# Rotary positions in a decoder step: halves of 32 rows exchanged by SyncE's DMAs instead of a permutation on TensorE

## The chip, the cores and the metric

The kernel runs on one core of one Trainium2 chip. The metric is the device time of one execution in microseconds, median of three runs. Besides the runs there is one profiled execution; its times, too, are in microseconds from the start of its span.

## What is computed

A step of a two-layer decoder for a prompt of 512 tokens and for eight samples of one new token each, 520 token columns in all. Layer 0 mixes tokens with a gated unit, layer 1 with latent attention; both are followed by a gated MLP with a short causal convolution. Everything is fp32. The change touches only the rotary part of layer 1: the 64 rotary numbers of the shared key and of each of the 8 query heads.

```python
def rope(x, pos):
    half = QK_ROPE // 2                                   # 32
    inv = 1.0 / (ROPE_THETA ** (jnp.arange(half) / half))
    ang = pos[:, None] * inv[None, :]
    cos, sin = jnp.cos(ang), jnp.sin(ang)
    x1, x2 = x[..., :half], x[..., half:]
    return concatenate([x1 * cos - x2 * sin, x2 * cos + x1 * sin], axis=-1)

kv  = rms_norm(h, kv_in_g) @ w_dkv                        # 256 latent + 64 rotary
ckv, kr = rms_norm(kv[..., :256], kv_g), rope(kv[..., 256:], pos)
cq  = rms_norm(h2 @ w_dq, q_g)                            # 512
q   = (cq @ w_uq).reshape(n, t, 8, 128 + 64)              # 128 plain, 64 rotary per head
q_pe = rope(q[..., 128:], pos)
```

## The kernel before

Features lie on the 128 partitions, the 520 tokens along the free axis. Each fp32 product is made of three products on rounded parts: weights and inputs are split into a high and a low part (float32r), and TensorE adds high x high, high x low and low x high in PSUM (`product`, line 702). The weights stream from HBM in units of 128 x 1024 numbers through four stages of `ws`; SyncE issues the loads in unit order. ScalarE copies a stage into the high part `wh` (`split`, line 1349), VectorE subtracts to get the low part `wl` (line 1806), and `w_low` counts the units that are ready. A load of unit n waits for the low part of unit n - 4 (`free`), a copy of a unit for the end of an earlier one (`slot_free`).

Every engine runs its own instruction list in order; semaphores tie them together. The order around the change is written out by hand:

- Units 124 to 126 give the latent keys `kvr` and the rotary key rows `krr`. The rotary rows stand twice on the partitions, as 64 + 64. Units 127 to 130 (`U_DQ`) give the query latent `cqr`; ScalarE squares it and makes its high part `cqh`, VectorE the low part `cql`. `rms("cq")` sums the squares on TensorE (lines 821 and 824), ScalarE makes the reciprocal root `r2`, first the logarithm (line 1373), then the exponential (line 1375).
- Units 131 to 136 (`U_UQ`) hold w_uq, two output tiles each: twelve tiles t = 0 to 11, each 24 matmuls (4 steps, 3 products, 2 halves of the tokens). Tiles 0 to 3 are the rotary rows of two heads each, tiles 4 to 11 the plain rows of one head each. Two PSUM slots take turns, so tile t waits until VectorE has emptied tile t - 2 (`evac_uq`; `q_tile`, line 2164) into `qrr` or `qn`.
- A rotation needs each row's partner, 32 partitions away. TensorE gets it by multiplying with a signed permutation matrix `perm` (line 1038 for the keys, `turn_q`, line 1052, for the query's four tiles, after tiles 4 to 7). fp32 matmuls show as two records each, so four for one rotation. VectorE's `rotate` then multiplies the permuted rows in PSUM with the sine (line 2151), the raw rows with the cosine (line 2152) and adds (line 2154). In VectorE's list the keys' rotation stands ahead of tile 0, the query's rotation j behind tile j + 5.
- Between tiles 10 and 11 TensorE transposes w_uk (line 1081, 16 matmuls), and waits for the rotations because they share PSUM banks.
- GpSimd gathers cached pages for the samples by indirect DMA (line 648): once the keys' rotation is done, pages of groups 0 and 1 (16 KB and 4 KB runs of 128 partitions), then group 2's latents; the rest after tile 11.
- Behind tile 11 come small matmuls that pick the sample columns (lines 1144, 1151), a transpose (line 1159), the samples' own scores (line 1171) and the expansion of the latent keys (line 1135). VectorE transposes gathered pages (`turn_keys`, line 2187) for the scores (line 1096). SyncE next loads w_o, after the last of these scores.

Of the kernel before, what the change touches and what calls it, by code (L numbers as in the profile page):

```python
# [7 lines left out]
ALU = mybir.AluOpType  # L8
# [6 lines left out]
P = 128  # L15
# [59 lines left out]
SSB = {n: sum(2 if m in ON_PE + HALVED else 1 for m, _, _ in GROUPS_SQ[:i]) for i, (n, _, _) in enumerate(GROUPS_SQ)}  # L75

K_SELH = 4 * P + 2 * T + NS
K_GRP = K_SELH + H
K_SELT = K_GRP + GRP  # L80
K_SUB = K_SELT + P
# [33 lines left out]
def constants():  # L115

    c = np.zeros((P, CONST_COLS), np.float32)
    c[:, 0:P] = np.eye(P, dtype=np.float32)
    half = ROPE // 2  # L120
    for m in range(P):
        d = m % ROPE

        c[m + half if d < half else m - half, P + m] = -1.0 if d < half else 1.0
    c[:, 2 * P:3 * P] = np.where(np.arange(P)[None, :] <= np.arange(P)[:, None], 0.0, 1e30)
    inv = np.float32(1.0) / (np.float32(10000.0) ** (np.arange(half, dtype=np.float32) / np.float32(half)))
    pos = np.concatenate([np.arange(SEQ), np.full(NS, PAST)]).astype(np.float32)
    ang = (pos[None, :] * inv[:, None]).astype(np.float32)
    c[:, 3 * P:3 * P + T] = np.tile(np.cos(ang), (4, 1))
    c[:, 3 * P + T:3 * P + 2 * T] = np.tile(np.sin(ang), (4, 1))  # L130
    for r in range(NS * H):
        c[r, 3 * P + 2 * T + r // H] = 1.0
    c[:, 3 * P + 2 * T + NS:4 * P + 2 * T + NS] = np.arange(P)[:, None] <= np.arange(P)[None, :]
    p = np.arange(P)
    c[:, K_SELH:K_SELH + H] = p[:, None] % 32 == np.arange(H)[None, :]
    c[:, K_GRP:K_GRP + GRP] = p[:, None] // 32 == np.arange(GRP)[None, :]
    c[:, K_SELT:K_SELT + P] = p[:, None] == p[None, :] % H
    c[:, K_SEL8:K_SEL8 + H] = p[:, None] % H == np.arange(H)[None, :]
    c[:, K_SELO:K_SELO + H] = p[:, None] % 32 == H * (p[:, None] // 32) + np.arange(H)[None, :]
    c[:, K_SUB] = p // NPG  # L140
    return c
# [46 lines left out]
def trunk(nc, a, outs):  # L188
    ctx = ExitStack()
    with ctx:  # L190
# [36 lines left out]
        tmp_base = top[0]  # L227
        sq, sqa, ut = sb("sq", [2, T]), sb("sqa", [T]), sb("ut", [2, T])
        arena = top[0]
        ident, perm = cst[:, 0:P], cst[:, P:2 * P]  # L230
        cmask = cst[:, 2 * P:3 * P]
        cos, sin = cst[:, 3 * P:3 * P + T], cst[:, 3 * P + T:3 * P + 2 * T]
        own = cst[:, 3 * P + 2 * T:3 * P + 2 * T + NS]
        keep = cst[:, 3 * P + 2 * T + NS:4 * P + 2 * T + NS]
        selh, grp = cst[:, K_SELH:K_SELH + H], cst[:, K_GRP:K_GRP + GRP]
        selt = cst[0:H, K_SELT:K_SELT + P]
        sel8, selo = cst[:, K_SEL8:K_SEL8 + H], cst[:, K_SELO:K_SELO + H]
# [99 lines left out]
        def S(name):  # L337
            return ctx.enter_context(nc.semaphore(name))
# [28 lines left out]
            "evac_up", "state_in", "tails", "conv_step", "conv_done", "gelu_done", "prod_done", "acth_ready", "actl_ready"))  # L367
        csT_done, csn_ready, csn_sent, m_ready = S("csT_done"), S("csn_ready"), S("csn_sent"), S("m_ready")

        evac_kv, evac_dq, evac_uq, rotk_done, rotk_step, ck_step, ckt_ready = (S(n) for n in (  # L370
            "evac_kv", "evac_dq", "evac_uq", "rotk_done", "rotk_step", "ck_step", "ckt_ready"))
        cqh_ready, cql_ready, rotq_done, rotq_step = (S(n) for n in (
            "cqh_ready", "cql_ready", "rotq_done", "rotq_step"))
        ql_read, qlT_done, ols_ready, olpT_done, oss_ready, osT_done, own_low, narrow_clear = (S(n) for n in (
            "ql_read", "qlT_done", "ols_ready", "olpT_done", "oss_ready", "osT_done", "own_low", "narrow_clear"))
        ukT_done, ukt_ready, ql_done, qsel_done, qz_clear, qz_v, qz_a, qown_ready, so_done, so_ready, sn_done, sn_ready, zpad = (S(n) for n in (
# [6 lines left out]
        okn_sent = [S(f"okn_sent{i}") for i in range(4)]  # L383
        pT_done, pts_ready, pv_done, osn_ready, olp_done, olT_ready, os_done, os_ready = (S(n) for n in (
            "pT_done", "pts_ready", "pv_done", "osn_ready", "olp_done", "olT_ready", "os_done", "os_ready"))
        s_done, s_masked, s_max, s_neg, p_exp, p_rec, p_norm, ppT_done, ppt_ready, ov_done, o_ready = (S(n) for n in (
            "s_done", "s_masked", "s_max", "s_neg", "p_exp", "p_rec", "p_norm", "ppT_done", "ppt_ready", "ov_done", "o_ready"))
        oh_ready, ol_ready, uq_half = S("oh_ready"), S("ol_ready"), S("uq_half")
        yT_done, y_ready, ys_ready = S("yT_done"), S("y_ready"), S("ys_ready")

# [83 lines left out]
        def _(sp):  # L474
# [59 lines left out]
            for t in range(3):  # L534
                n = U_KV + t
                free(n)
                if t < 2:
                    put(n, n % STAGES, w_dkv[:, t * P:(t + 1) * P], KD)
                else:

                    for c in range(2):
                        dst = ws[:, n % STAGES, :].rearrange("p (k c) -> p k c", c=P)[:, :, c * ROPE:(c + 1) * ROPE]
                        sp.dma_start(dst, w_dkv[:, CL:CL + ROPE].rearrange("(k p) c -> p k c", p=P)).then_inc(
                            d_stage[n % STAGES], 16)
            for t in range(KQ):
                n = U_DQ + t
                free(n)
                put(n, n % STAGES, w_dq[:, t * P:(t + 1) * P], KD)
            for j in range(6):
                n = U_UQ + j  # L550
                free(n)
                for e in range(2):
                    if j >= 2:
                        col = (2 * (j - 2) + e) * (NOPE + ROPE)
                        put(n, n % STAGES, w_uq[:, col:col + NOPE], KQ, off=e * KQ * P)
                    else:
                        for hh in range(2):
                            col = (4 * j + 2 * e + hh) * (NOPE + ROPE) + NOPE
                            dst = ws[:, n % STAGES, e * KQ * P:(e + 1) * KQ * P].rearrange("p (k c) -> p k c", c=P)
                            sp.dma_start(dst[:, :, hh * ROPE:(hh + 1) * ROPE],  # L560
                                         w_uq[:, col:col + ROPE].rearrange("(k p) c -> p k c", p=P)).then_inc(
                                d_stage[n % STAGES], 16)

            sp.wait_ge(ch_done, CHUNKS * NS)
            for t in range(KD):
# [127 lines left out]
        def _(pe):  # L693
# [339 lines left out]
                if t == 0:  # L1033
                    rms("kv")

            pe.wait_ge(evac_kv, 3)
            for b in range(2):
                mm = pe.matmul(psum[:, 4 + b, 0:HB], perm, krr[:, b * HB:(b + 1) * HB], start=True, stop=True)
            mm.then_inc(rotk_done, 1)
            rms("cq")  # L1040

            def turn_q(t):

                pe.wait_ge(evac_uq, t + 1)
                if t == 0:
                    pe.wait_ge(rotk_step, 2)
                elif t == 1:
                    pe.wait_ge(ln_done, SSB["cq"] + 1)
                else:
                    pe.wait_ge(rotq_step, 2 * t - 2)  # L1050
                for b in range(2):
                    mm = pe.matmul(psum[:, 4 + 2 * (t % 2) + b, 0:HB], perm, qrr[:, t, b * HB:(b + 1) * HB], start=True, stop=True)
                mm.then_inc(rotq_done, 1)

            for t in range(12):
                n = U_UQ + t // 2
                if t == 0:
                    pe.wait_ge(evac_dq, 3)
                elif t == 1:
                    pe.wait_ge(evac_dq, 4)  # L1060
                else:
                    pe.wait_ge(evac_uq, t - 1)
                slot = (7 + t) % 2
                pe.wait_ge(w_low, n + 1)
                for k in range(KQ):
                    if t == 0:
                        pe.wait_ge(cql_ready, k + 1)
                    mm = product(n, slot, weight_slot(n), k, (t % 2) * KQ + k, cqh, cql, k == 0, k == KQ - 1)
                if t % 2:
                    mm.then_inc(mm_done, 1)  # L1070
                else:
                    mm.then_inc(uq_half, 1)
                if 4 <= t < 8:
                    turn_q(t - 4)
                if t == 10:

                    pe.wait_ge(d_uk, 16)
                    pe.wait_ge(rotq_step, 8)
                    for h in range(H):
                        for c in range(KC):  # L1080
                            mm = pe.transpose(psum[:, 4 + h // 2, (h % 2) * CL + c * P:(h % 2) * CL + (c + 1) * P], uk[:, c, h * P:(h + 1) * P], ident)
                        if h % 2:
                            mm.then_inc(ukT_done, 1)
# [717 lines left out]
        def _(dve):  # L1801
# [343 lines left out]
                if t < KQ - 2:  # L2145
                    ahead_static(U_DQ + t + 1)

            def rotate(dst, raw_, rot, tmp, done, step, n):

                dve.wait_ge(done, n + 1)  # L2150
                dve.tensor_tensor(halves(tmp), rot, halves(sin), ALU.mult)
                dve.tensor_tensor(dst, raw_, cos, ALU.mult).then_inc(step, 1)
                dve.wait_ge(step, 2 * n + 1)
                dve.tensor_tensor(dst, dst, tmp, ALU.add).then_inc(step, 1)

            rotate(krt[:, :], krr[:, :], psum[:, 4:6, 0:HB], ut[:, 0, :], rotk_done, rotk_step, 0)
            dve.wait_ge(r_ready, SSB["cq"] + 1)
            def q_tile(t):
                if t % 2:
# [11 lines left out]
            for t in range(12):  # L2171
                q_tile(t)
                if 5 <= t < 9:
                    j = t - 5
                    wait(dve, rotq_step, 2 * j - 2)
                    rotate(qr[:, j, :], qrr[:, j, :], psum[:, 4 + 2 * (j % 2):6 + 2 * (j % 2), 0:HB], ut[:, j % 2, :], rotq_done, rotq_step, j)

            def turn_keys(s, c):
# [215 lines left out]
```

## Time and profile before

| | us |
|---|---|
| median of 3 runs | 1407.5 (1407.42 to 1407.6) |
| profiled execution, its own time | 1416.75 |
| its span, first to last instruction | 1414.8 |
| TensorE busy in the span | 1379.7 (98%) |
| VectorE busy | 890.3 (63%) |
| ScalarE busy | 538.7 (38%) |
| GpSimd busy | 176.3 (12%) |
| mean granted TensorE clock | 0.999 |

The page lists busy time by engine, DMA by queue, the chain of work that ended last and the costliest groups of instructions. In the timeline a row has start, duration, engine, source line, operation, output and inputs, and in brackets the idle time of the engine before it with what ended it.
### The profile page before, as it was taken

The page shows a single profiled execution, that of the slowest core. Times are in us where ns is not written, and L with a number is a line of the kernel's source. Part 1 is how long each engine was busy: PE and PEld are TensorE (multiplying, and loading weights), DVE is VectorE, ACT ScalarE, POOL GpSimd, SP SyncE. Part 2 cuts the span into 40 slices and gives each one's busy share as a digit, 9 for nine tenths or more (in the row PEclk, how much of TensorE's full clock was granted, in tenths as well). Part 3 has the DMA queues.
Part 4 walks back from the last instruction along what each step waited for, and adds up shares of the span by engine and source line. Part 5 has one row for each costly group of instructions (what it writes and reads, how often), then busy time and mean ns, then how long its engine had stood idle before and what let it go on. Part 6 is the DMA issues. An engine that isn't in the chain of part 4 may idle for free.

```text
span 1414.8 us, 30499 instructions
## 1 busy us (share of the span) xinstructions
PE 1379.7 (98%) x11819; PEld 1302.3 (92%) x11819; DVE 890.3 (63%) x1516; ACT 538.7 (38%) x881; POOL 176.3 (12%) x339
## 2 busy tenths in 40 slices
PE   8999999999999999999999889999999999999998
PEld 7999999999999999999989845458999999999997
DVE  4544665327888888733375577574678888884334
ACT  5535444236322222233374222444643222223334
POOL 2000000000222222110001110100021223221000
PEclk9999999999999999999999999999999999999999
DMA  8432222332333332233334464301323333323322
GB/s 235 112 89 75 76 74 76 91 90 75 91 89 92 97 93 85 66 95 95 105 89 146 179 253 158 101 1 46 90 61 103 89 89 89 92 77 91 94 86 76
DMA packets 224443, 138.22 MB, mean 98 GB/s; under 512 B 12711, under 2 KB 220743, under 8 KB 223329
## 3 DMA queue, kind: packets, MB, share of 16 engines
q1 hardware_dynamic: 219688, 112.38, 27.6%
q0 software_dynamic: 4512, 24.69, 4.6%
q8 instruction: 53, 0.87, 0.3%
q14 instruction: 22, 0.17, 0.0%
q10 hardware_dynamic: 168, 0.11, 0.0%
HBM read 133.84 MB, written 3.67 MB: 97 GB/s over the span
## 4 chain that ended last, share of the span: by engine, by line
PE 91%; DVE 4%; ACT 2%; issue 2%; DMA 0%; another core or an unknown queue 0%; ACTq 0%; DVEq 0%
PE psum L702 79%; PE psum L1135 2%; DVE kt L2187 1%; PE psum L1267 1%; PE psum L1292 1%; PE psum L1096 1%; PE psum L899 1%; PE psum L1118 1%; PE psum L1270 1%; PE psum L1281 0%; PE psum L885 0%; PE psum L837 0%; DMA xs<-in_x_prompt 0%; ACT wh L1349 0%; DVE wl L1806 0%
## 5 line engine op out<-in xcount | busy, mean ns | idle before, releaser
L1806 DVE TENSOR_TENSOR wl<-ws,wh 128x1024 fp32r<-128x1024 f32 x211 | 258.4, 1225 | 310.5 <-ACT wh L1352 174.6
L702 PE MATMUL psum<-xh,wh 128*128 128x260 f32 x2000 | 409.0, 284 | 3.2 <-DVE xl L1825 1.8
L702 PE MATMUL psum<-xh,wl 128*128 128x260 f32 x2000 | 406.3, 283 | 0.0
L702 PE MATMUL psum<-xl,wh 128*128 128x260 f32 x2000 | 405.5, 283 | 0.0
L702 PEld LDWEIGHTS psum<-xh,wh 128*128 128x128 f32 x2000 | 310.4, 189 | 4.6 <-issue 2.2
L702 PEld LDWEIGHTS psum<-xh,wl 128*128 128x128 f32 x2000 | 310.1, 189 | 0.0
L702 PEld LDWEIGHTS psum<-xl,wh 128*128 128x128 f32 x2000 | 309.5, 189 | 0.0
L1352 ACT ACTIVATE wh<-ws 128x1024 fp32r<-128x1024 f32 x144 | 152.0, 1056 | 297.8 <-PE psum L702 297.8
L702 PE MATMUL psum<-acth,wh 128*128 128x260 f32 x704 | 147.5, 284 | 0.6 <-DVE wl L1806 0.6
L702 PE MATMUL psum<-acth,wl 128*128 128x260 f32 x704 | 146.1, 282 | 0.0
L702 PE MATMUL psum<-actl,wh 128*128 128x260 f32 x704 | 145.9, 282 | 0.0
L1349 ACT ACTIVATE wh<-ws 128x1024 fp32r<-128x1024 f32 x67 | 70.9, 1058 | 145.0 <-PE psum L702 140.6
L702 PEld LDWEIGHTS psum<-acth,wh 128*128 128x128 f32 x704 | 110.3, 188 | 1.3 <-DVE wl L1806 1.0
L702 PEld LDWEIGHTS psum<-actl,wh 128*128 128x128 f32 x704 | 110.5, 188 | 0.1
L702 PEld LDWEIGHTS psum<-acth,wl 128*128 128x128 f32 x704 | 110.3, 188 | 0.0
L1591 ACT ACTIVATE cc<-cc 128x536 f32<-128x536 f32 x44 | 28.7, 653 | 161.3 <-DVE cc L2068 161.3
L608 POOL COPY cs<-ab 128x2 f32 (+1 forms) x88 | 44.2, 502 | 347.0 <-DVE ab L2049 347.0
L2065 DVE SCALAR_TENSOR_TENSOR cc<-ab,pt,cc 128x536 f32<-128x536 f32 x88 | 68.3, 777 | 12.2 <-DVE cc L2063 6.1
L2068 DVE SCALAR_TENSOR_TENSOR cc<-ab,pt,cc 128x536 f32<-128x536 f32 x88 | 68.4, 777 | 12.1 <-DVE cc L2065 4.7
L2047 DVE TENSOR_TENSOR ab<-psum,r 128x260 f32<-128x260 f32 x88 | 37.5, 427 | 33.4 <-PE psum L702 22.4
L702 PE MATMUL psum<-ush,wh 128*128 128x260 f32 x256 | 54.6, 284 | 0.0
L702 PE MATMUL psum<-ush,wl 128*128 128x260 f32 x256 | 54.1, 283 | 0.0
(311 smaller groups left out, 1841.6 us busy)
## 6 DMA issues: line engine op xcount, KB each, us to landing
ws<-in_w_up SPq DMA_DIRECT2D x88, 512.0 KB, 3.8
ws<-in_w_in_a SPq DMA_DIRECT2D x32, 512.0 KB, 4.2
ws<-in_w_down SPq DMA_DIRECT2D x30, 384.0 KB, 3.3
ws<-in_w_down SPq DMA_DIRECT2D x28, 320.0 KB, 3.1
ws<-in_w_out_a SPq DMA_DIRECT2D x16, 512.0 KB, 3.9
ws<-in_w_o SPq DMA_DIRECT2D x8, 512.0 KB, 4.4
xn<-in_x_prompt SPq DMA_DIRECT2D x4, 512.0 KB, 7.7
ws<-in_w_dq SPq DMA_DIRECT2D x4, 512.0 KB, 6.5
```

What stands on the lines that cost most here:

```text
L608: pool.tensor_copy(cs[:, 0:2, bass.ds(f, 1)].rearrange("p k o -> p (k o)"), ab[:, u % 2, SEQ:SEQ + 2])
L702: mm = pe.matmul(psum[:, 2 * slot + b, 0:HB], w, r[:, k, b * HB:(b + 1) * HB], start=st, stop=en)
L899: mm = pe.matmul(psum[:, 5, c * P:(c + 1) * P], vn[:, c, :], wmt[:, bass.ds(g, 1), :].rearrange("p o t -> p (o t)"), start=True, stop=True)
L1096: mm = pe.matmul(psum[32 * g:32 * g + 32, s % 2, 0:P], qz[:, 2 * c + e, s, :], kt[:, n % KRING, e, g * P:(g + 1) * P], start=(c == 0 and e ...
L1135: mm = pe.matmul(psum[:, 4 + g % 4, :], lw, r, start=(c == 0), stop=(c == KC - 1))
L1349: act.activation(weights(n)[0], ws[:, slot4, :], ACT.Copy).then_inc(w_high, 1)
L1352: act.activation(wh[:, slot2, :], ws[:, slot4, :], ACT.Copy).then_inc(w_high, 1)
L1591: act.activation(cc[:, 0, :], cc[:, 0, :], ACT.Gelu_apprx_tanh).then_inc(gelu_done, 1)
L1806: dve.tensor_tensor(low_, ws[:, slot4, :], f32(high), ALU.subtract).then_inc(w_low, 1)
L2047: dve.tensor_tensor(ab[:, b, 2:2 + HB], a_b[:, 0, 0:HB], r1[:, 0:HB], ALU.mult)
L2065: dve.scalar_tensor_tensor(out=cc[:, b, :], in0=ab[:, b, 1:1 + CW_], scalar=w[1], in1=cc[:, b, :], op0=ALU.mult, op1=ALU.add)\
L2068: dve.scalar_tensor_tensor(out=cc[:, b, :], in0=ab[:, b, 2:2 + CW_], scalar=w[2], in1=cc[:, b, :], op0=ALU.mult, op1=ALU.add)\
```

## The change

The permutation matmuls go. SyncE copies each tile's rows within SBUF with four DMAs of 32 rows, so that each block of 32 changes place with its neighbour: for the keys from `krr` to `krt`, ahead of the loads of unit 133; for the query from `qrr` to `qr`, four times four DMAs, behind all loads of w_uq. Each tile has a semaphore of its own, which reaches 64 when its four DMAs have landed, and `rotate` waits for that. The sign moves into the sine table; `rotate` multiplies the exchanged rows with the sine in place, the raw rows with the cosine into a temporary, and adds. `rms("cq")` moves from ahead of tile 0 to ahead of the last of its four steps. The transposes of w_uk no longer wait for the rotations, but for ScalarE's logarithm of "cq", which reads the same banks. The mask `keep` takes the columns of `perm` in the table of constants.

```diff
-    for m in range(P):
-        d = m % ROPE
-
-        c[m + half if d < half else m - half, P + m] = -1.0 if d < half else 1.0
+    c[:, P:2 * P] = np.arange(P)[:, None] <= np.arange(P)[None, :]
...
-    c[:, 3 * P + T:3 * P + 2 * T] = np.tile(np.sin(ang), (4, 1))
+    c[:, 3 * P + T:3 * P + 2 * T] = np.tile(np.sin(ang), (4, 1)) * np.where(np.arange(P) % ROPE < half, -1, 1)[:, None]
...
@@ SyncE
+            def swap_halves(dst, src, sent):
+
+                for lo in range(0, P, ROPE // 2):
+                    sp.dma_start(dst[lo:lo + ROPE // 2, :], src[lo ^ (ROPE // 2):(lo ^ (ROPE // 2)) + ROPE // 2, :]).then_inc(sent, 16)
+
...
             for j in range(6):
                 n = U_UQ + j
                 free(n)
+                if j == 2:
+                    sp.wait_ge(evac_kv, 3)
+                    swap_halves(krt, krr, d_swapk)
...
+
+            for t in range(4):
+                sp.wait_ge(evac_uq, t + 1)
+                swap_halves(qr[:, t, :], qrr[:, t, :], d_swapq[t])
@@ TensorE
-            pe.wait_ge(evac_kv, 3)
-            for b in range(2):
-                mm = pe.matmul(psum[:, 4 + b, 0:HB], perm, krr[:, b * HB:(b + 1) * HB], start=True, stop=True)
-            mm.then_inc(rotk_done, 1)
-            rms("cq")
-
-            def turn_q(t):
-
-                pe.wait_ge(evac_uq, t + 1)
-                if t == 0:
-                    pe.wait_ge(rotk_step, 2)
-                elif t == 1:
-                    pe.wait_ge(ln_done, SSB["cq"] + 1)
-                else:
-                    pe.wait_ge(rotq_step, 2 * t - 2)
-                for b in range(2):
-                    mm = pe.matmul(psum[:, 4 + 2 * (t % 2) + b, 0:HB], perm, qrr[:, t, b * HB:(b + 1) * HB], start=True, stop=True)
-                mm.then_inc(rotq_done, 1)
-
...
                 for k in range(KQ):
                     if t == 0:
+                        if k == KQ - 1:
+                            rms("cq")
                         pe.wait_ge(cql_ready, k + 1)
...
-                if 4 <= t < 8:
-                    turn_q(t - 4)
                 if t == 10:
 
                     pe.wait_ge(d_uk, 16)
-                    pe.wait_ge(rotq_step, 8)
+                    pe.wait_ge(ln_done, SSB["cq"] + 1)
@@ VectorE
-            def rotate(dst, raw_, rot, tmp, done, step, n):
-
-                dve.wait_ge(done, n + 1)
-                dve.tensor_tensor(halves(tmp), rot, halves(sin), ALU.mult)
-                dve.tensor_tensor(dst, raw_, cos, ALU.mult).then_inc(step, 1)
+            def rotate(dst, raw_, tmp, sem, value, step, n):
+
+                dve.wait_ge(sem, value)
+                dve.tensor_tensor(dst, dst, sin, ALU.mult)
+                dve.tensor_tensor(tmp, raw_, cos, ALU.mult).then_inc(step, 1)
                 dve.wait_ge(step, 2 * n + 1)
                 dve.tensor_tensor(dst, dst, tmp, ALU.add).then_inc(step, 1)
...
                     wait(dve, rotq_step, 2 * j - 2)
-                    rotate(qr[:, j, :], qrr[:, j, :], psum[:, 4 + 2 * (j % 2):6 + 2 * (j % 2), 0:HB], ut[:, j % 2, :], rotq_done, rotq_step, j)
+                    rotate(qr[:, j, :], qrr[:, j, :], ut[:, j % 2, :], d_swapq[j], 64, rotq_step, j)
```

## Rows read from the trace of the kernel before

**Rows 1.** The page, part 4: shares of the chain that ended last, by engine.
```profile
PE 91%; DVE 4%; ACT 2%; issue 2%; DMA 0%; another core or an unknown queue 0%; ACTq 0%; DVEq 0%
```

**Rows 2.** The chain in order of time, 735 to 830: start, duration, what.
```profile
764.91 0.88 PE psum L1038 x4
...
766.66 0.88 PE psum L824 x4
767.54 14.41 PE psum L702 x120
781.95 0.88 PE psum L1052 x4
...
790.22 1.11 PE psum L1052 x4
...
795.09 8.64 PE psum L702 x72
803.74 1.75 PE psum L1081 x16
805.48 2.91 PE psum L702 x24
```

**Rows 3.** Timeline of VectorE: start, duration, line, operation, idle time before it.
```profile
767.64 0.69 DVE L2151 TENSOR_TENSOR ut<-psum,cst 128x520 f32<-128x520 f32 x1
...
795.40 1.23 DVE L1806 TENSOR_TENSOR wl<-ws,wh 128x1024 fp32r<-128x1024 f32 x1 [0.45 <-ACT wh L1349]
796.54 0.69 DVE L2151 TENSOR_TENSOR ut<-psum,cst 128x520 f32<-128x520 f32 x1
...
798.50 0.69 DVE L2164 SCALAR_TENSOR_TENSOR qn<-psum,r 128x520 f32<-128x520 f32 x1
799.11 0.69 DVE L2151 TENSOR_TENSOR ut<-psum,cst 128x520 f32<-128x520 f32 x1
```

**Rows 4.** Timeline of ScalarE in the same stretch.
```profile
768.25 0.69 ACT L1373 ACTIVATE r<-psum,eps 128x520 f32<-128x520 f32 x1
...
769.52 1.04 ACT L1349 ACTIVATE wh<-ws 128x1024 fp32r<-128x1024 f32 x1
...
794.31 1.06 ACT L1349 ACTIVATE wh<-ws 128x1024 fp32r<-128x1024 f32 x1 [7.45 <-PE psum L702]
```

**Rows 5.** SyncE's transfers: two timeline rows, and line 560's issues (ns min/median/max, first to last).
```profile
748.29 0.92 SPq L481 DMA_DIRECT2D ws<-in_w_uq  x2
...
772.40 1.19 SPq L481 DMA_DIRECT2D ws<-in_w_uq  x2
...
L560 SPq DMA_DIRECT2D ws<-in_w_uq x8: 368/507/509, 733.3 to 747.0; - x8
```

**Rows 6.** Time to landing: line 560's eight, and the last w_uq load (773 to 774).
```profile
DMA to landing us min/median/max: 2.4/2.7/2.7
...
ws<-in_w_uq SPq DMA_DIRECT2D x1, 256.0 KB, 21.2
```

**Rows 7.** DMA by queue (packets, MB, share of 16 engines): 782 to 784, then 790 to 792.
```profile
q0 software_dynamic: 54, 0.88, 103.5%
q1 hardware_dynamic: 54, 0.03, 4.6%
...
q0 software_dynamic: 40, 0.41, 48.9%
q1 hardware_dynamic: 393, 0.20, 32.6%
```

**Rows 8.** TensorE by microsecond: window, length, busy, granted clock, DMA share, GB/s; its wait before.
```profile
815.00:816.00 1.00, 0.34 (x4) 0.87 0.87 344
816.00:817.00 1.00, 1.00 (x6) 0.50 1.12 344
...
819.00:820.00 1.00, 1.00 (x3) 0.93 1.01 389
...
PE psum L1171 <- DVE qown L2204: 4.0, 1, 4.0
```

More of the change, by code:

```diff
@@ L75 @@
 SSB = {n: sum(2 if m in ON_PE + HALVED else 1 for m, _, _ in GROUPS_SQ[:i]) for i, (n, _, _) in enumerate(GROUPS_SQ)}
-K_SELH = 4 * P + 2 * T + NS
+K_SELH = 3 * P + 2 * T + NS
 K_GRP = K_SELH + H
@@ L129, in constants @@
     c[:, 3 * P:3 * P + T] = np.tile(np.cos(ang), (4, 1))
-    c[:, 3 * P + T:3 * P + 2 * T] = np.tile(np.sin(ang), (4, 1))
+    c[:, 3 * P + T:3 * P + 2 * T] = np.tile(np.sin(ang), (4, 1)) * np.where(np.arange(P) % ROPE < half, -1, 1)[:, None]
     for r in range(NS * H):
         c[r, 3 * P + 2 * T + r // H] = 1.0
-    c[:, 3 * P + 2 * T + NS:4 * P + 2 * T + NS] = np.arange(P)[:, None] <= np.arange(P)[None, :]
     p = np.arange(P)
@@ L229, in trunk @@
         arena = top[0]
-        ident, perm = cst[:, 0:P], cst[:, P:2 * P]
+        ident, keep = cst[:, 0:P], cst[:, P:2 * P]
         cmask = cst[:, 2 * P:3 * P]
@@ L233, in trunk @@
         own = cst[:, 3 * P + 2 * T:3 * P + 2 * T + NS]
-        keep = cst[:, 3 * P + 2 * T + NS:4 * P + 2 * T + NS]
         selh, grp = cst[:, K_SELH:K_SELH + H], cst[:, K_GRP:K_GRP + GRP]
@@ L368, in trunk @@
         csT_done, csn_ready, csn_sent, m_ready = S("csT_done"), S("csn_ready"), S("csn_sent"), S("m_ready")
[L370 to L373, printed above, removed]
+        evac_kv, evac_dq, evac_uq, d_swapk, rotk_step, ckt_ready = (S(n) for n in (
+            "evac_kv", "evac_dq", "evac_uq", "d_swapk", "rotk_step", "ckt_ready"))
+        cqh_ready, cql_ready, rotq_step = (S(n) for n in ("cqh_ready", "cql_ready", "rotq_step"))
+        d_swapq = [S(f"d_swapq{i}") for i in range(4)]
         ql_read, qlT_done, ols_ready, olpT_done, oss_ready, osT_done, own_low, narrow_clear = (S(n) for n in (
@@ L385, in trunk @@
             "pT_done", "pts_ready", "pv_done", "osn_ready", "olp_done", "olT_ready", "os_done", "os_ready"))
-        s_done, s_masked, s_max, s_neg, p_exp, p_rec, p_norm, ppT_done, ppt_ready, ov_done, o_ready = (S(n) for n in (
-            "s_done", "s_masked", "s_max", "s_neg", "p_exp", "p_rec", "p_norm", "ppT_done", "ppt_ready", "ov_done", "o_ready"))
+        s_done, s_masked, s_max, p_exp, p_rec, p_norm, ppT_done, ppt_ready, ov_done, o_ready = (S(n) for n in (
+            "s_done", "s_masked", "s_max", "p_exp", "p_rec", "p_norm", "ppT_done", "ppt_ready", "ov_done", "o_ready"))
         oh_ready, ol_ready, uq_half = S("oh_ready"), S("ol_ready"), S("uq_half")
@@ L2146, in _ @@
                     ahead_static(U_DQ + t + 1)
-            def rotate(dst, raw_, rot, tmp, done, step, n):
-                dve.wait_ge(done, n + 1)
-                dve.tensor_tensor(halves(tmp), rot, halves(sin), ALU.mult)
-                dve.tensor_tensor(dst, raw_, cos, ALU.mult).then_inc(step, 1)
+            def rotate(dst, raw_, tmp, sem, value, step, n):
+                dve.wait_ge(sem, value)
+                dve.tensor_tensor(dst, dst, sin, ALU.mult)
+                dve.tensor_tensor(tmp, raw_, cos, ALU.mult).then_inc(step, 1)
                 dve.wait_ge(step, 2 * n + 1)
                 dve.tensor_tensor(dst, dst, tmp, ALU.add).then_inc(step, 1)
-            rotate(krt[:, :], krr[:, :], psum[:, 4:6, 0:HB], ut[:, 0, :], rotk_done, rotk_step, 0)
+            rotate(krt[:, :], krr[:, :], ut[:, 0, :], d_swapk, 64, rotk_step, 0)
             dve.wait_ge(r_ready, SSB["cq"] + 1)
```

## Prediction

> **What bounds the kernel now.** I read the page first: TensorE carries 91% of the chain that ended last, all other engines together 6% [rows 1]. So a TensorE instruction that goes should shorten the run, unless something else becomes late in that place. I then read the chain in order of time around the rotation [rows 2]. The rotation of the keys is 0.88 us in it; of the query's rotations the first is quoted with 0.88 and the third with 1.11 us, between products of 24 matmuls; 120 matmuls, five products, take 14.41 us, so a product is 2.88 us. I call the twelve query products 0 to 11, and the VectorE instructions that empty their PSUM (line 2164) evictions 0 to 11. Product t starts only after eviction t-2, and product 11 is also behind the transposes of line 1081, 1.75 us. It ends at 808.39 (805.48 + 2.91), the point at which I compare. The work behind it is issued by waits on it (the last GpSimd gathers, the memsets, the transposed keys), so what product 11 gains or loses I carry to the end of the kernel in full.
>
> **What goes.** Five rotations on TensorE, 5 x 0.88 = 4.4 us (the fourth is 0.88 as well, and the second, which the chain passes by, is four matmuls like them), and the wait of rotation 2 for VectorE. That one starts at 790.22, while product 6 would have ended at 781.95 + 0.88 + 2.88 + 0.88 + 2.88 = 789.47: 0.75 us. Together 5.15 us of TensorE's path. VectorE keeps three passes for a rotation, from 796.54 to 798.50, where the next eviction starts: 1.96 us [rows 3]. Only the operands change, one of them from PSUM to SBUF; for fp32 rows of 520 elements both take 0.69 to 0.70 us there, so I cost it at zero. The new constants, with the sign folded into the sine, shrink one early load by 64 KB, which nothing waits for at that point: zero.
>
> **What moves.** The sum of squares for "cq" (lines 821 and 824, 0.88 us each, one of them quoted [rows 2]) moves behind three quarters of product 0. Product 0 now starts at 764.91, the sum stands from 767.07 to 768.83, product 0 ends at 769.55 and product 1 at 772.43. But ScalarE's logarithm now waits for 768.83 instead of starting at 768.25 after its table load. From its start to the weight copy are 1.27 us, from a copy's start to VectorE's low part 1.09, and that takes 1.23 [rows 3, 4]: 768.87 + 3.59, the weights of product 2 are ready near 772.5. That is TensorE's own time, so it costs about 0.1 us. Products 2 to 7 follow without a gap, and product 7 ends at 772.5 + 6 x 2.88 = 789.8. Before, product 8 started at 795.09. TensorE is 5.3 us ahead there.
>
> **What is added.** Four transfers of 32 rows of 2080 bytes for the keys and sixteen for the queries, all issued by SyncE. The keys' four stand in front of a weight load issued at 748.3 [rows 5], which ScalarE copies only after the weights of product 2, begun at 769.52 [rows 4]. An issue takes 0.37 to 0.51 us [rows 5], so four cost up to 2 us against 20 us of slack; and they land near 753 by the 2.7 us of a load on quiet engines [rows 6], well before VectorE turns the keys at 767.64 [rows 3]. Zero. The SyncE waits for evictions 1 to 4 hold up nothing: the next thing queued behind them is the first load of w_o, which waits for the last scores of the sample group.
>
> The queries' sixteen are the dispute. The exchange of tile 0 can be issued once SyncE has issued the last w_uq load (772.40 to 773.59 [rows 5]) and eviction 0 has ended, hence about 773.6 to 775.4; that of tile 3 about 779.8 to 781.5. Beside them GpSimd's gathers run (the software queue): they take 103.5% of the 16 engines' time between 782 and 784 and still 48.9% between 790 and 792 [rows 7]. The same trace shows what a SyncE transfer gets there. The second part of that last w_uq load took 21.2 us from its issue near 772.8, so it landed at 794.0, where eight others of w_uq, half as large, took 2.4 to 2.7 us on quiet engines [rows 6]. The packet counts tell why: between 782 and 784 the SyncE queue got 54 packets against the gathers' 54, one for one, though theirs have 16 KB and these 512 bytes; between 790 and 792, when the gathers ran out, it got 393 [rows 7]. (The Trainium skill, "DMA: Bandwidth & Descriptors", section "Queues, rings and completion order", says that an engine takes packets from its queues in turn and consumes one queue in ring order; the 54 to 54 agrees.) The exchanges are issued on the same queue behind that load. I therefore take them to move after it.
>
> How long they move themselves no row shows. From below: 8 packets an engine and tile at 2080 bytes, by the gathers' rate (0.88 MB in 2 us on 16 engines is 28 GB/s each), is 0.6 us a tile. From above: a fresh landing of 2.7 us. I take the near one, 0.7 us, because they stream behind a queue that is already draining: tile 0 lands at 794.7 (bounds 793.0, if the slow last packets of the load don't share its engines, and 796.7), the others within 3 us more.
>
> **Who waits.** VectorE stands in program order: eviction 5, low weights, rotation 0, eviction 6. Product 5 now ends at 784.0, the copy follows near 784.5 and the low weights end at 786.9; there rotation 0 would start without the wait. It now starts at 794.7; 1.96 us later, at 796.7, eviction 6 starts and ends at 797.4. Product 8 needs it, so TensorE idles from 789.8 to 797.4, 7.6 us, and starts 2.35 us later than before. VectorE goes on from 797.3: rotation 1 (1.96), eviction 7 (0.61 to the next start), the low weights of the late load (1.14), rotation 2 (1.96) [rows 3]; eviction 8 starts at 803.0 and ends at 803.7. Product 10 needs that; products 8 and 9 end at 803.2. Then 803.7 + 2.88 + 1.75 + 2.88 = 811.2 for product 11: 2.8 us late.
>
> **The clock.** After 4.0 us in which TensorE idled ahead of line 1171 the granted clock reads 0.87, 0.50, 0.50, 0.50 and 0.93 in the microseconds from 815 to 820, i.e. 1.2 instead of 2.4 GHz for 0.26 + 3 + 0.14 = 3.4 us; that loses 1.7 us of work [rows 8]. The new stall is nearly twice as long. (The Trainium skill, "TensorE: Matmul & The Clock Gate", section "What's actually happening", has the same two levels, the low one after idleness, and the trace agrees.) So product 8 ends at 797.44 + 2.88 + 1.7 = 802.0, product 9 at 804.9, past the 803.7 of VectorE; product 11 at 804.9 + 2.88 + 1.75 + 2.88 = 812.4. That is **4.0 us later than 808.39**. The bounds of the landing make it 2.3 to 6.0, a low clock for twice as long adds 1.7.
>
> The profiled execution took 1416.75 us (span 1414.8); the sum makes it 1420.8. The median of the runs is 1407.5, 9.25 lower, and the difference carries over: 1407.5 + 4.0 = **1411.5 us**. A measurement of this kernel can tell about 0.2%, 2.8 us, from no change.
>
> **Rivals.**
> - The exchanges land soon. For it: no row shows a transfer of this kind, and if they are not held in order behind the load, 8 packets at one gather packet each (16 KB at 28 GB/s, 0.59 us) are some 5 us, so tile 0 lands near 781, before 786.9. VectorE and TensorE don't stall at product 8. But the late w_uq load still lands at 794.0; it is hidden now, since ScalarE's copy waits until 794.31 for TensorE anyway [rows 4]. Copy 794.05, low weights 795.14, rotation 2 at 796.28, eviction 8 until 798.9, product 10 at 799.0, product 11 ends at 806.5: 1.9 us gained, **1405.6 us**. (The skill's DMA page, section "Anatomy of one DMA", puts the fixed cost of a transfer near 2.0 us; by that alone tile 0 would land near 777, with the same end, and here the 21.2 us speak against it.) Against it: the one-for-one packets. 13%.
> - All of the removed time is gained, since the load lands early as well: 1407.5 - 4.7 = **1402.8 us**. It needs the DMA engines less full than the rows show. 5%.
> - The stall comes, but the clock stays up or tile 0 lands before 794: 1.3 to 2.8 us, around **1409.7 us**. Against it: the row of 0.50. 12%.
> - The stall is longer: exchanges from SBUF to SBUF go at half the rate or slow packets come last, and the clock stays low twice as long: 6 to 9 us, around **1415 us**. It decides from a landing of tile 0 after 796.7. 12%.
> - The forecast, slower by 2.8 to 6 us (1410.3 to 1413.5): 58%.
>
> **How the numbers follow.** The likeliest case gives 1411.5. The range 1408.0 to 1416.5 holds the forecast, the milder case and most of the longer stall, 8 in 10; outside are the two gains and the far tail. Slower by over 0.2% is the forecast and the longer stall, 0.70. Within 0.2% are the milder stall and most of the early landing (1.9 us is below 2.8), 0.24. Faster is the full gain and a little of the early landing, 0.06.
>
> **What would show it.** Right: products 0 to 7 run 5 us earlier; VectorE idles some 8 us ahead of rotation 0 with the exchange's transfer as releaser; TensorE idles 7 to 8 us ahead of product 8 and the granted clock reads 0.50 after it; the exchanges of tile 0 show some 20 us to landing. Wrong: rotation 0 starts near 787, or the exchanges show 3 to 6 us to landing; or product 2 waits over 0.5 us for its weights, which would mean that the moved sum of squares costs more than I give it.

## The result and the profile after

The changed kernel takes 1414.55 us in the median of four runs (1412.85 to 1415.64), the kernel before 1407.55 us on the same chip (1407.42 to 1407.78). The ratio is 1.0046, with a 95% interval of 1.0034 to 1.0058: 7.0 us slower. A second measurement beside other kernels gave 1.0046 again (1.0029 to 1.0063).

| | before | after |
|---|---|---|
| median of the runs, us | 1407.55 | 1414.55 |
| profiled execution shown, us | 1416.75 | 1412.85 |
| its span, us | 1414.8 | 1411.1 |
| TensorE busy, us | 1379.7 | 1371.5 |
| mean granted TensorE clock | 0.999 | 0.996 |

The two spans can't be compared: the execution traced before was 9.2 us above the median of its runs, and most of that lies behind product 11 (experiment 1). So I compare the stretch of the change. In the trace after, the last w_dq product ends and product 0 starts at 763.80; before, the last w_dq product ends at 764.91 and the keys' rotation starts. So the numbers of the trace after stand 1.11 us earlier on the same scale.

From the page of the kernel after, busy time and shares of the chain that ended last:

```profile
PE 1371.5 (97%) x11799; PEld 1296.9 (92%) x11799; DVE 889.9 (63%) x1516; ACT 538.9 (38%) x881; POOL 175.2 (12%) x339
...
PE 90%; DVE 4%; ACT 3%; DMA 2%; issue 2%; SPq 0%; ACTq 0%; DVEq 0%
```

A DMA stands in the chain with 2% of the span; before there was none [rows 1]. The chain in order of time (start, duration, what) answers to [rows 2]; lines 828 and 831 are the sum of squares, 2139 to 2142 the rotation, 1069 the transposes of w_uk:

```profile
765.96 0.88 PE psum L828 x4
766.84 0.89 PE psum L831 x4
...
775.66 19.54 DMA qr<-qrr
...
795.22 0.70 DVE qr L2139
795.92 0.62 DVE ut L2140
...
796.56 0.70 DVE qr L2142
797.26 0.62 DVE qn L2152
...
797.92 10.47 PE psum L709 x72
808.39 1.75 PE psum L1069 x16
810.14 2.91 PE psum L709 x24
```

It is the fourth and last exchange of the first query tile: its issue starts at 775.66, and it lands 19.54 us later. Then VectorE rotates, eviction 6 ends, and products 8 to 10 run, in 10.47 us instead of 8.64 [rows 2]. Product 11 ends at 813.05, i.e. 814.16 on the scale of before, 5.77 us later than 808.39. From the end of the last w_dq product to product 11's end there were 43.48 us before and 49.25 after.

Who waited there (engine, output and line, releaser: us in total, times, longest), and ScalarE's copy of the late load:

```profile
PE psum L709 <- DVE qn L2152: 8.9, 1, 8.9
...
DVE qr L2139 <- DMA qr<-qrr: 9.6, 1, 9.6
...
794.21 1.06 ACT L1337 ACTIVATE wh<-ws 128x1024 fp32r<-128x1024 f32 x1 [9.82 <-DMA ws<-in_w_uq]
```

The transfers: SyncE's issues of line 543 (ns min/median/max), then KB each and median us from issue to landing, of the second half of the last w_uq load and of the first exchange; the SyncE queue between 792 and 795 (packets, MB, share of 16 engines); and all packets by size between 792 and 793:

```profile
L543 SPq DMA_DIRECT2D qr<-qrr x16: 590/1114/2587, 772.6 to 790.7; - x16
L543 SPq DMA_DIRECT2D krt<-krr x4: 587/590/618, 747.2 to 749.1; - x4
...
ws<-in_w_uq SPq DMA_DIRECT2D x1, 256.0 KB, 22.4
qr<-qrr SPq DMA_DIRECT2D x1, 65.0 KB, 19.6
...
q1 hardware_dynamic: 558, 0.72, 109.4%
...
DMA packets 194, 0.23 MB, mean 229 GB/s; under 512 B 48, under 2 KB 96, under 8 KB 194
```

The second half of the load took 22.4 us where it had taken 21.2 [rows 6]: it landed at 794.2, and tile 0 was complete at 795.2. Once the gathers were done, the queue moved 0.72 MB in 3 us with all engines full, 0.24 MB a microsecond. The exchanges didn't wait for the whole load, though. Between 792 and 793 the queue moved 98 packets of over 2 KB, which are rows of exchanges, beside 48 of the load's 512 bytes. The four exchanges of a tile count on one semaphore, so the profile's landing of the first is the time when a quarter of the count is in: 772.6 + 19.6 = 792.2; three quarters are in at 793.1. VectorE waits for the last quarter.

TensorE's windows (length, busy, granted clock, DMA share, GB/s), which answer to [rows 8]:

```profile
790.00:792.00 2.00, 0.00 (x0) 0.80 0.96 256
792.00:794.00 2.00, 0.00 (x0) 0.50 1.10 233
...
798.00:799.00 1.00, 1.00 (x5) 0.50 0.00 0
...
801.00:802.00 1.00, 1.00 (x9) 0.78 0.00 0
802.00:803.00 1.00, 1.00 (x11) 1.00 0.00 0
```

The clock is down to 1.2 GHz in the stall and stays there for 3.5 us after product 8's start at 797.92.

### The profile page after: what moved, and what is told of

Its sections match the earlier page's. It is cut to its first block, busy times and chain, and to the rows that moved or that the text cites. A ratio compares the mean times of both kernels' runs of the same rounds, so it can differ in the third digit from the quotient of the medians.

```text
span 1411.1 us, 30476 instructions
## 1 busy us (share of the span) xinstructions
PE 1371.5 (97%) x11799; PEld 1296.9 (92%) x11799; DVE 889.9 (63%) x1516; ACT 538.9 (38%) x881; POOL 175.2 (12%) x339
## 4 chain that ended last, share of the span: by engine, by line
PE 90%; DVE 4%; ACT 3%; DMA 2%; issue 2%; SPq 0%; ACTq 0%; DVEq 0%
PE psum L709 78%; PE psum L1123 2%; DMA qr<-qrr 1%; PE psum L1255 1%; PE psum L1280 1%; DVE kt L2175 1%; PE psum L906 1%; PE psum L1106 1%; PE psum L1084 1%; PE psum L1258 1%; PE psum L1269 0%; PE psum L892 0%; ACT xh L1466 0%; DMA xs<-in_x_prompt 0%; ACT wh L1337 0%
```

## The experiments

The question was why the exchanges land late and what the lateness costs. The theory: they stand in order behind the last w_uq load on SyncE's queue, and that queue gets one small packet for each large one of GpSimd's gathers. The rivals: exchanges within SBUF are slow of themselves; or the engines are so full that place and queue don't matter. The table gives for each kernel the time from the end of the last w_dq product to product 11's end in its trace, less the 43.48 us of before, and the difference of its median to that of the kernel before on the same chip. The ratio on record is not the quotient of these two medians and can differ from it by 0.1% (experiments 5 and 6).

| run | what is different | stretch, us | timed, us | ratio (95%) |
|---|---|---|---|---|
| after | | +5.8 | +7.0 | 1.0046 (1.0034 to 1.0058) |
| 1 | kernel before again | 0.0 | +0.1 | 1.0001 (0.9992 to 1.0011) |
| 2 | gathers held for the exchanges | -4.9 | -5.5 | 0.9958 (0.9941 to 0.9974) |
| 3 | exchanges ahead of the load | +6.3 | +6.3 | 1.0042 (1.0025 to 1.0059) |
| 4 | dummies in the stall | +5.9 | +5.7 | 1.0039 (1.0024 to 1.0053) |
| 5 | kernel after again | +6.9 | +5.2 | 1.0046 (1.0029 to 1.0063) |
| 6 | exchanges on ScalarE's queue | +5.8 | +6.8 | 1.0056 (1.0039 to 1.0073) |
| 7 | before, gathers held | 0.0 | -0.3 | 1.0003 (0.9993 to 1.0012) |
| 8 | rotations two evictions later | +2.2 | +2.5 | 1.0016 (1.0007 to 1.0026) |
| 9 | as 2, sum of squares first | -4.5 | -4.9 | 0.9962 (0.9948 to 0.9976) |
| 10 | gathers held for the load alone | -5.0 | -4.7 | 0.9964 (0.995 to 0.9978) |
| 11 | one gather less beside them | +2.6 | +2.1 | 1.0013 (1.0003 to 1.0022) |

The first column is one execution, the second a median. They agree within 0.6 us except for the kernel after (1.2, and 1.7 the other way in experiment 5) and experiment 6 (1.0). Behind product 11 the first trace of before has 606.4 us left and every other trace 597.9 to 599.3, whatever the kernel. So what product 11 gains or loses does reach the end, to within some 0.7 us, and I look for the causes in this stretch.

**1. The kernel before, a second trace.** No edit.

> The kernel before, once more, for a second trace. The trace shown before took 9.25 us more than the median of its runs. If that excess lies in the sample group's part (the wait of 3.8 us ahead of line 1171 and samples 1 to 4 at 8.2 us each instead of 7.2), this trace reads about 1408 us with those waits gone, and product 11 still ends 8.39 us after 800 on the same scale. Timed: 1407.5 +- 0.3.

The execution took 1408.15 us. The median was 1408.12, 0.3 above the range expected, beside 1407.99 of the other measurement on that chip. The chain:

```profile
804.41 2.91 PE psum L702 x24
...
811.23 0.59 PE psum L1171 x6
...
828.30 1.92 PE psum L1135 x4
...
835.53 1.91 PE psum L1135 x4
```

Product 11 ends at 807.32, 43.48 us after the end of the last w_dq product, to the hundredth as in the first trace. Line 1171 starts 3.9 us behind it, in the first trace 7.3, and two samples shown are 7.2 us apart, there 8.2. The stretch of the change is the same in both. Of the 8.6 us between the two executions 7.5 lie behind product 11 and 1.1 ahead of the stretch. What made the first slow is open.

**2. The gathers held until the exchanges have landed.**

```diff
             pool.wait_ge(rotk_step, 2)
+            pool.wait_ge(d_swapq[3], 64)
             for g in range(2):
```

> The changed kernel, but GpSimd issues its five gathers only after the last exchange has landed. Queue theory (the exchanges stand behind the w_uq load on SyncE's queue, and that queue gets one small packet for each of the gathers' 16 KB ones): without gathers the load lands in some 3 us, the exchanges of tile 0 near 778, those of tile 3 near 784; no stall ahead of product 8; the gathers end near 802, in time for their first use at 809; the removed 5.15 us are gained, 1402.4 us. Rival (the exchanges are slow of themselves, 1.1 us for an issue and more to land): tile 0 lands after 787, tile 3 after 792, the gathers end after 810 and the time is 1408 or more.

1402.5 us against 1407.99, as expected to 0.1 us. The chain, the issues of the exchanges and their landing:

```profile
772.75 26.25 PE psum L710 x216
799.00 1.75 PE psum L1070 x16
800.74 2.91 PE psum L710 x24
...
L543 SPq DMA_DIRECT2D qr<-qrr x16: 512/590/1004, 773.6 to 783.4; - x16
...
qr<-qrr SPq DMA_DIRECT2D x16, 65.0 KB, 2.0
```

Products 2 to 10 are one row of 216 matmuls without a gap. An exchange on quiet engines is issued in 0.59 us and lands in 2.0. It is not slow of itself, and the rival that held this is out.

**3. The exchanges ahead of the last load.**

```diff
+                if j == 5:
+                    for t in range(4):
+                        sp.wait_ge(evac_uq, t + 1)
+                        swap_halves(qr[:, t, :], qrr[:, t, :], d_swapq[t])
...
-            for t in range(4):
-                sp.wait_ge(evac_uq, t + 1)
-                swap_halves(qr[:, t, :], qrr[:, t, :], d_swapq[t])
```

> The changed kernel, but SyncE issues the sixteen exchanges ahead of the last w_uq load (unit 136) instead of behind it; gathers as they are. Queue theory: tile 0 waits for 8 packets an engine at one gather packet each, so it lands 5 to 7 us after its issue, before 787; no stall ahead of product 8. The load is issued some 10 us later and lands at 794 to 797, so product 10 waits 2 to 4 us; 1405 to 1408 us. Rival (engines full of gathers delay every transfer until they are done, whatever its place in the queue): tile 0 still lands after 791 and the time stays at 1413 or more.

The mechanism came as the theory said, the time as the rival did: 1414.25 us. Waits of VectorE and TensorE, and ScalarE's copy of unit 136:

```profile
PE psum L709 <- DVE qn L2152: 9.6, 1, 9.6
DVE qr L2139 <- DMA qr<-qrr: 0.5, 1, 0.5
...
799.80 1.06 ACT L1337 ACTIVATE wh<-ws 128x1024 fp32r<-128x1024 f32 x1 [15.04 <-DMA ws<-in_w_uq]
```

VectorE waited 0.5 us in all for exchanges; rotation 0 started at 785.95. So the place in the queue decides who is late. But the load, issued at 782.8, landed at 799.8 instead of the 794 to 797 I had given it, and the stall went whole to product 10. Between 782 and 794 none of the queue's 354 packets had the load's 512 bytes: now the load stood behind the exchanges.

**4. Dummies in the stall.**

```diff
+                    if t == 8:
+                        pe.wait_ge(ln_done, SSB["cq"] + 1)
+                        warm(36)
                     pe.wait_ge(evac_uq, t - 1)
```

> The changed kernel with 36 dummy matmuls of 128 columns (about 8 us of TensorE) in the stall ahead of product 8, their result unused. Clock theory: the granted clock stays at 1.00 when product 8 starts and about 1.7 us come back: 1412.8 us against 1414.5. Rival (VectorE's chain of evictions and rotations sets product 10, the clock costs nothing): 1414.5, unchanged.

The dummies filled 8.2 of the 10.2 us, and the clock stayed up:

```profile
794.00:796.00 2.00, 2.00 (x20) 1.00 0.75 186
796.00:798.00 2.00, 1.18 (x11) 1.00 0.08 29
798.00:800.00 2.00, 0.77 (x6) 1.00 0.00 0
```

From the start of rotation 0 (796.52) to the end of product 11 (813.29) are 16.8 us; in the first trace of the kernel after they are 17.8, in the second (experiment 5) 18.9. So, by these single traces, the clock costs 1.1 to 2.1 us of the end; the rest of what it takes from the matmuls is hidden behind VectorE, whose eviction 8 released product 10 here. The timed 1413.69 us can't be told from the kernel after; in its traced execution the exchange landed 1.2 us later on the same scale.

**5. The kernel after, a second trace.** No edit.

> The changed kernel once more, for a second trace and beside the others. Timed 1413 to 1415.5. If the landing of tile 0's exchange sets the time, rotation 0 starts between 795 and 798, and product 11 ends 17.8 us after it, as in the first trace.

1413.58 us, 1.0046 again. Rotation 0 starts at 794.77, 0.2 us before the range expected; product 11 ends 18.9 us later, not 17.8. The chain and the windows name the difference:

```profile
797.48 11.56 PE psum L709 x72
...
802.00:803.00 1.00, 1.00 (x6) 0.50 0.00 0
803.00:804.00 1.00, 1.00 (x9) 0.80 0.00 0
```

Products 8 to 10 take 11.56 us instead of 8.64: the low clock lasted 5.9 us from product 8's start, against 3.5 in the first trace. It costs 2.9 us of matmuls here and 1.8 there, with the same kernel.

**6. The exchanges on ScalarE's queue.**

```diff
-            for t in range(4):
-                sp.wait_ge(evac_uq, t + 1)
-                swap_halves(qr[:, t, :], qrr[:, t, :], d_swapq[t])
-
...
+            def exchange(t):
+                act.wait_ge(evac_uq, t + 1)
+                for lo in range(0, P, ROPE // 2):
+                    act.dma_start(qr[lo:lo + ROPE // 2, t, :], qrr[lo ^ (ROPE // 2):(lo ^ (ROPE // 2)) + ROPE // 2, t, :]).then_inc(d_swapq[t], 16)
+
             for j in range(-1, 4):
                 ahead_static(U_UQ + j)
+                if j < 2:
+                    exchange(j + 1)
+                if j == 1:
+                    exchange(3)
```

> The changed kernel, but ScalarE issues the query's sixteen exchanges, on its own DMA queue, tile 0 behind its copy of unit 132, tile 1 behind 133, tiles 2 and 3 behind 134. Gathers and w_uq loads as they are. Queue theory: the exchanges no longer stand behind the load, tile 0 lands before 786 and product 8 isn't late; the load lands at 794 to 796 and holds product 10 for 3 us or more; product 11 ends near 806.5, or near 808 if the clock falls: 1406 to 1408.5 us. Rival (the engines are full, so every queue's transfers come after the gathers): 1413 or more.

1415.18 us: the theory's number fell, though not its mechanism. Landing of the exchanges and of the load's two halves, then the packets of the three queues between 786 and 788 (gathers, ScalarE, SyncE), then the load's user:

```profile
qr<-qrr ACTq DMA_DIRECT2D x16, 65.0 KB, 12.4
ws<-in_w_uq SPq DMA_DIRECT2D x2, 256.0 KB, 24.7
...
q0 software_dynamic: 108, 0.40, 64.2%
q10 hardware_dynamic: 111, 0.17, 25.5%
q1 hardware_dynamic: 111, 0.06, 11.0%
...
798.29 1.06 ACT L1333 ACTIVATE wh<-ws 128x1024 fp32r<-128x1024 f32 x1 [14.41 <-DMA ws<-in_w_uq]
```

VectorE waited for no exchange at all, but the load landed at 798.3, 4 us later than in the kernel after, and TensorE stalled 9.0 us ahead of product 10. The packet counts say why: three queues share the engines packet for packet, so the load gets one in three where it had one in two. (The Trainium skill, "DMA: Bandwidth & Descriptors", section "Issuing engines are not separate DMA queues", says that transfers of all issuers run on the same DMA engines and interleave there, and that another issuer saves only issue time. The equal counts agree; for the exchanges more was saved, since they no longer stood behind the load, and the load's second half paid for it, 27.0 us instead of 22.4.)

**7. Control: the kernel before with the gathers held.**

```diff
             pool.wait_ge(rotk_step, 2)
+            pool.wait_ge(evac_uq, 5)
             for g in range(2):
```

> Control: the kernel before (permutation on TensorE), with GpSimd's five gathers held until eviction 4 (about 782 instead of 770.5). If holding the gathers is worth something by itself, it shows here: ScalarE's copy of unit 136 waits for TensorE anyway, so nothing, 1407.5 to 1408.2 us. If it gains 2 us or more here, part of what the second experiment gained is not the exchange's.

1408.08 us against 1408.42, ratio 1.0003 (0.9993 to 1.0012); the load lands in 3.8 us there, and the stretch is 43.48 us as before. Holding the gathers, here to 782.4, in experiment 2 to 786.3, is worth nothing by itself. What experiment 2 gains is the permutation's time.

**8. The rotations two evictions later.**

```diff
-                if 5 <= t < 9:
-                    j = t - 5
+                if 7 <= t < 11:
+                    j = t - 7
...
             dve.wait_ge(mm_done, U_O)
+            dve.wait_ge(rotq_step, 8)
             dve.memset(mxa[:, :], 0.0).then_inc(mx_step, 1)
```

> The changed kernel, but VectorE's rotation j stands behind eviction j + 7 instead of j + 5. If the loss is VectorE standing in order before a late exchange, product 8 is not late any more (it starts near 789.8) and the stall goes to product 10, which waits for the late load and rotation 0 (ready near 799): product 11 ends at 806.5 to 808, 1406.5 to 1408.5 us. Rival (the traffic costs as such): 1413 or more.

1410.9 us, 2.4 more than the top of my range. The stall is nearly halved and has moved to product 10; the last two rows are its granted clock (0.50) between 798 and 800 and ScalarE's copy of the late load:

```profile
PE psum L709 <- DVE qn L2152: 4.9, 1, 4.9
...
799.83 5.14 PE psum L709 x24
...
798.00:800.00 2.00, 0.17 (x1) 0.50 0.00 0
...
794.90 1.06 ACT L1337 ACTIVATE wh<-ws 128x1024 fp32r<-128x1024 f32 x1 [10.34 <-DMA ws<-in_w_uq]
```

Product 10 starts at 799.8 where I expected 799, but takes 5.14 us instead of 2.88: the granted clock fell in this stall of 4.9 us too, which I had left out. The later place of the rotations takes 3.6 us off the stretch of the kernel after (4.7 against its second trace), so VectorE's program order is about a third of what lies between that kernel and experiment 2 (10.7 to 11.8 us). The rest hangs on the load, which lands at 794.9: behind it VectorE makes the low weights, turns tile 0 and only then runs eviction 8, which releases product 10.

**9. As experiment 2, the sum of squares back ahead of product 0.**

```diff
+            rms("cq")
             for t in range(12):
...
-                        if k == KQ - 1:
-                            rms("cq")
```

> The second experiment's kernel (exchanges, gathers held), with the sum of squares for cq back ahead of product 0. It asks what moving the sum is worth now that no rotation stands ahead of it. If TensorE then waits for the last square, which ScalarE ends near 766.4, it idles 0.5 to 0.7 us there, and the time is 0.5 us above the second experiment's, 1403.0; if the sum had better stayed, it is 0.1 us below.

The stretch is 39.01 us against 38.57 in experiment 2, so moving the sum is worth 0.4 us. The cause is a wait that the keys' rotation used to cover:

```profile
PE psum L832 <- ACT sq L1375: 0.6, 1, 0.6
```

The timed 1402.97 against 1402.5 us, on another chip, can't tell it.

**10. The gathers held until the load has landed.**

```diff
             pool.wait_ge(rotk_step, 2)
+            pool.wait_ge(d_stage[(U_UQ + 5) % STAGES], staged(U_UQ + 5))
             for g in range(2):
```

> The changed kernel, but GpSimd holds the gathers only until the last w_uq load has landed (about 776), so that the exchanges run beside the gathers with nothing ahead of them on their queue. By one packet each in turn, a tile's 8 packets an engine take about 4.7 us: tiles 0 to 3 land near 781, 786, 790 and 795, each just in time for its rotation, and the gathers end near 796: 1402.5 to 1404 us. Rival (beside gathers every exchange is late): 1408 or more.

1403.17 us against 1407.84, as expected. Tiles 1 to 3 land beside the gathers; the exchanges issued near 781 and near 783, and VectorE's one wait:

```profile
qr<-qrr SPq DMA_DIRECT2D x3, 65.0 KB, 8.7
...
qr<-qrr SPq DMA_DIRECT2D x3, 65.0 KB, 12.8
...
DVE qr L2140 <- DMA qr<-qrr: 1.9, 1, 1.9
```

They land up to 13.7 us after their issue, beside full engines, and still in time. SyncE's queue again gets as many packets as the gathers' (101 and 98 between 784 and 786). That is a price which a tile's few packets an engine can pay; the load's 64 (512 KB in packets of 512 bytes on 16 engines) can't. TensorE has no gap.

**11. One gather less.**

```diff
             pool.wait_ge(cql_ready, KQ)
-            gather(lat, runs_c, 2)
...
             pool.wait_ge(rotq_step, 8)
+            gather(lat, runs_c, 2)
             gather(lar, runs_r, 2)
```

> The changed kernel, but the last of the five early gathers (2 MB of 7.3) is issued behind product 11 with the rest. If the end of the gathers sets when load and exchanges land, both come 4 to 5 us earlier, rotation 0 starts near 791, the stall ahead of product 8 shrinks to 4 us and the time is 1409 to 1411. If the landing has a cause of its own, 1413 or more.

1409.91 us. VectorE's rotation 0 and TensorE's wait ahead of product 8:

```profile
791.32 0.70 DVE qr L2138
...
PE psum L708 <- DVE qn L2151: 4.9, 1, 4.9
```

With 2 MB less on the engines rotation 0 starts 3.9 us earlier than in the kernel after and the stall is 4 us shorter. So the end of the gathers sets the landing.

## Why the prediction was right, and by how much it missed

It gave 1411.5 us, slower, within 1408.0 to 1416.5. 1414.55 us is inside; the loss is 7.0 us where 4.0 were forecast.

**What goes** was sized right: 5.15 us, and experiments 2 and 10, in which nothing stands in the way, gain 4.9 and 5.0 in the stretch and 5.5 and 4.7 timed.

**What moves** was right: product 2 waits 0.2 us for its weights (0.1 forecast). The prediction didn't say that the sum would have had to wait 0.6 us at its old place once the rotation ahead of it was gone; experiment 9 shows it.

**What is added** for the keys cost nothing: issued in 0.59 us each, landed in 2 us.

**The landing of tile 0 was mis-sized.** The step read "I take the near one, 0.7 us ... tile 0 lands at 794.7". On the scale of the trace after that is 793.6; rotation 0 started at 795.2, 1.6 us later. The load itself ended 1.2 us later than before (794.2 against 771.71 + 21.3 = 793.0 in the second trace of before), and I had held its landing fixed. "I therefore take them to move after it" doesn't hold for the 16 engines together: rows of exchanges moved beside the load's last packets, and three quarters of tile 0's count were in at 793.1. That this is what delayed the load is a guess that no run tests. Then the last quarter came 1.0 us behind the load instead of 0.7: I had priced the tile at the gathers' rate, 0.88 MB in 2 us, and the queue moved 0.24 MB a microsecond there, 1.1 us for a tile of 266 KB.

**Who waits** was right in each link. VectorE idled 9.6 us ahead of rotation 0 (some 8 forecast), TensorE 8.9 us ahead of product 8 (7.6 forecast), and from rotation 0 to the end of eviction 6 are 2.66 us (2.7 forecast).

**The clock** was right in kind and its spread too small. In the first trace it takes 1.8 us of products 8 to 10 (1.7 forecast), in the second 2.9. Its net price was right too: the prediction's sum puts it at 1.2 us (812.4 against 811.2), experiment 4 at 1.1 and 2.1. Landing and clock account for the first trace: 4.0 + 1.6 + 0.1 is 5.7, against 5.77. The median lies another 1.7 us above that execution (1412.85). The second trace's longer low clock would give 1.1 of that; the rest I can't place.

**The rivals.** "The exchanges land soon", at 1.9 us gained, was wrong in its price, not only in its chance. Experiments 3 and 6 brought the exchanges in early, and nothing was gained, because the load then landed at 799.8 and 798.3 instead of at the 794.0 that the rival kept. A transfer's landing beside others is no constant that can be carried over when a second stream joins it. Its other price, some 5 us for a tile, was too low as well: in experiment 3 the last exchange of tile 0 took 8.4 us. I had counted 8 packets an engine and tile, but ScalarE's queue in experiment 6 moved 768 for the four tiles, 12 an engine and tile; beyond the 512 rows that is one small packet for each exchange and engine. (The 2.0 us that the prediction quotes there from the Trainium skill, "DMA: Bandwidth & Descriptors", section "Anatomy of one DMA", are given for transfers that GpSimd issues. SyncE's exchanges took 2.0 us as well, but on quiet engines.) "All is gained" needed engines less full than the rows showed; experiments 2 and 10 made them so, and its 1402.8 us came out as 1402.5 and 1403.2.

## What to carry to other kernels

Before a matmul is replaced by a DMA, look at what else the DMA engines do in that stretch and what is queued ahead of it: the exchange of 0.59 us to issue and 2.0 us to land took 19.5 us here. A load that now hides behind the work that is removed becomes the next to be late. The remedy was one wait on GpSimd: bulk gathers that are needed 38 us after their issue (770.5 and 809.2 in the trace of before) don't have to run beside small urgent transfers, and with them held the same change is 0.42% faster than the kernel before (interval 0.26 to 0.59%) instead of 0.46% slower.

## What the runs showed of the hardware beyond what I expected

- The issue of an exchange takes 0.59 us in the median on quiet engines. Beside the gathers and behind the unfinished load, in the kernel after, it takes 1.11, up to 2.59. The gathers alone don't do that: beside them it was 0.59 ahead of the load (experiment 3) and behind a landed one (experiment 10), and 0.61 on ScalarE's queue (experiment 6).
- Queues with work share the engines packet for packet, whatever the size: 54 and 54 with two queues [rows 7], 108, 111 and 111 with three (experiment 6).
- Rows of 2080 bytes from SBUF to SBUF, with the load's last packets among them, moved at 0.24 MB a microsecond with the engines at 109% share; the gathers' packets of 16 KB at 0.44.
- The granted clock fell in a stall of 4.9 us too (experiment 8), and after the restart it stayed low for 3.5 us in one execution of the same kernel and 5.9 us in another.
